# Tiles transposed by VectorE instead of TensorE in the experts and in two output stages, and VectorE's order changed in an attention stage

## The chip, the cores and the metric

The kernel runs on one core of a Trainium2 chip. The metric is the device time of one execution in microseconds (us), from start to end; less is better. The kernel before takes 2359.63 us, the median of 3 runs between 2356.37 and 2359.7 us. The engines of a core work in parallel, each through its own list of instructions in order, and wait for one another on semaphores: TensorE (PE: matrix products, PEld: its weight loads), VectorE (DVE), ScalarE (ACT), GpSimd (POOL) and SyncE (SP, which here issues DMAs). On-chip memory is SBUF (the tile called `arena`) and PSUM, into which TensorE writes (`banks`, 8 banks of 512 fp32 columns, 128 partitions each).

## The reference, cut to what matters

All arrays are fp32, with 1024 tokens of 1024 columns. Five parts follow one another:

```python
x = mla_swa_layer(x, ...)           # latent and window attention, ends in x + (...) @ w_out
x = fox_layer(x, ...)               # attention of 16 heads with forget gates:
    # h = rms_norm(x, g); z = h @ w_in -> q, k, v, f, gate
    # o = causal softmax attention with decay
    # x + (o * silu(gate)) @ w_out
x = rms_norm(x, g_final)
x = layer_norm(alpha * x + hybrid_mixer(x, ...))
x = layer_norm(alpha * x + memory_cross_attention(x, mem, ...))
x = layer_norm(alpha * x + grouped_moe(x, ...))
```

`grouped_moe` sends each token to 2 of 16 experts of its best group:

```python
scores = sigmoid(xt @ router_w)     # best group of 4 experts, the 2 best experts in it
hb = silu(xb @ w_gate[e]) * (xb @ w_up[e])      # xb: the rows of expert e, 1024 wide
yb = hb @ w_down[e]                             # 256 -> 1024
y = (gate * yb[dest]).sum(1)
```

## The kernel before, in words

TensorE contracts over partitions, so whatever a product reads on its left must lie with the contracted columns on partitions. After each layer a tile of 128 tokens by 1024 columns has to be transposed: "turned". Before, every turn is 8 TensorE instructions (line 175, called by `turn_tile`), each a 128x128 block, into two PSUM banks; ScalarE copies one bank to SBUF and VectorE the other.

**The output stages of layers 1 and 2** (`out1`, `out2`: the class `PairStep` with sq true; `pe_out_pairs`, `act_pairs_rms`, `dve_pairs_rms`, `pool_pairs`). They multiply by w_out, add to x, take the root-mean-square norm and turn the result. Tiles are handled in four pairs p with seven half-size products each (a Strassen-like scheme; 4 matmuls of 512 columns each). The seven products rotate over four PSUM banks; VectorE's additions 1 to 6 (`dve_pair`, lines 1417 to 1435) and one copy of ScalarE (`act_pair_first`) empty them, so product i of the rotation waits for the addition four products earlier. GpSimd adds too (lines 1500 to 1508) and makes the left operands of the next pair (`pool_left_pair`, lines 1469 to 1477). Tiles 2p-2 and 2p-1 are turned after products 1 and 3 of pair p, tiles 6 and 7 at the end. `out2` begins with pair 1. A turn waits until the two banks of the turn before are copied out (`ht_a` counts ScalarE's copies, `ht_v` VectorE's).

**The fox stage** (`pe_fox`, `act_fox`, `dve_fox`, `pool_fox`) has 16 units u, two per pair of heads. Odd units are the longer ones. A unit holds scores, largest values, exponentials, sums and weighted values, and beside them the seven products of a quad (`pe_quad`, `dve_quad`), which project the next heads' q, k, v and gates. The products alternate between two PSUM banks, and product 4 waits for `dve_quad(u, 2)`, line 1826. `dve_fox_gate` (line 1871) multiplies gates, in odd units only. `dve_fox_out` takes the reciprocal of the sums (line 2100) and multiplies twice (lines 2108 and 2111). VectorE's list is the order of the code in `dve_fox`.

**The experts** (`pe_moe`, `act_moe`, `dve_moe`, `pool_moe`, `sp_moe`). There are 17 items x: 16 experts and one spare block in the middle. GpSimd gathers 128 rows from x_scratch into one of four buffers (`gather`, line 3568); 21 blocks are gathered, 17 "m" and 4 "s" (shared by four experts, 32 rows each). Each block is turned into one of six buffers XT. For item x TensorE makes gate and up (64 matmuls of up to 160 columns, "up" below) into banks 0 and 1, then turns block x+1 through banks 4 and 5, then makes the down projection of item x-1 (4 matmuls of 512 columns, and 16 or more for an "s" block after each fourth expert) into banks 2, 3 or 6, 7. ScalarE takes tanh (line 3848), VectorE finishes the hidden values (lines 3882 and 3889), and half of a down projection goes out through each of them (lines 3862 and 3902). GpSimd adds these rows in DRAM (`pool_put`, line 3675). When 16 of 21 have landed (`all_put`), SyncE loads the last down weights and all the tokens again, and ScalarE and VectorE do the last norm on 13 units of 128 rows (lines 3612 to 3626). Weights come by one DMA per item, in four buffers, three items ahead.

The two lines with which a turn sets the order are

```python
P.wait_ge(ht_a, st.a + t)           # pe_pair_turn, output stages
P.wait_ge(ht_v, st.v + t)
```

## Time and profile before

| what | us |
|---|---|
| median of 3 runs (lowest, highest) | 2359.63 (2356.37, 2359.7) |
| the profiled execution's own time | 2361.24 |
| its span (first to last instruction) | 2359.9 |
| PE busy | 2270.2 (96%) |
| DVE busy | 1274.5 (54%) |
| ACT busy | 599.0 (25%) |
| POOL busy | 725.3 (31%) |

The output stage of layer 1 lies at about 524 to 622 us of the span, the fox stage at 630 to 1217, the output stage of layer 2 at 1226 to 1322, the experts from 2095 to the end. In a row of the timeline stand the start, the length, the engine, the line, the operation, its operands, the number merged into the row, and in brackets how long the engine stood idle before it and which engine and line ended that. "Forms" keep shapes apart: 128x256 is 128 partitions by 256 elements. TensorE's granted clock (PEclk) is 1.00 nearly everywhere; at the beginning of the experts, after the router, it is lower for some 40 us.

### The profile page before, as it was taken

How to read it: one execution, taken by the hardware profiler on the slowest of the kernel's cores; microseconds unless marked ns; L12 is line 12 of the kernel's file. 1: busy time of each engine (PE TensorE's matmuls, PEld its weight loads, DVE VectorE, ACT ScalarE, POOL GpSimd, SP SyncE). 2: the span in 40 equal slices, each digit the busy share in tenths (PEclk: the TensorE clock that was granted, in tenths of full speed). 3: DMA queues.
4: the chain of work that ended last, by engine and by line, in shares of the span. 5: the costliest groups of instructions: out<-in, count | busy, mean ns of one | idle time of the engine just before them, and what ended most of it. 6: DMA issues, size and time to landing. Idle time of an engine off the chain costs nothing.

```text
span 2359.9 us, 25622 instructions
## 1 busy us (share of the span) xinstructions
PE 2270.2 (96%) x9497; PEld 1310.6 (56%) x9497; DVE 1274.5 (54%) x2585; ACT 599.0 (25%) x1373; POOL 725.3 (31%) x565
## 2 busy tenths in 40 slices
PE   8899999999999999999999999999999999969996
PEld 4677656764444444444444566664464464457884
DVE  4544424554577787787773556666641254652217
ACT  2344433331223223323321211112110031111115
POOL 1000000026456565556455000003652006512215
PEclk9999999999999999999999999999999999979998
DMA  7000210032011101101125410112253022287976
GB/s 241 1 1 1 90 36 1 1 109 82 35 36 36 34 20 37 30 25 36 48 78 151 112 36 14 45 36 83 87 187 107 0 72 101 100 294 232 313 248 266
DMA packets 134971, 204.35 MB, mean 87 GB/s; under 512 B 17480, under 2 KB 75720, under 8 KB 134840
## 3 DMA queue, kind: packets, MB, share of 16 engines
q1 hardware_dynamic: 127208, 183.61, 23.2%
q0 software_dynamic: 6768, 18.80, 2.9%
q8 instruction: 78, 1.28, 0.2%
q14 instruction: 53, 0.43, 0.1%
q10 hardware_dynamic: 864, 0.22, 0.0%
HBM read 172.26 MB, written 36.19 MB: 88 GB/s over the span
## 4 chain that ended last, share of the span: by engine, by line
PE 83%; DVE 8%; issue 3%; POOL 3%; DMA 1%; ACT 1%; SPq 0%; POOLq 0%; DVEq 0%; ACTq 0%
PE banks L172 78%; PE banks L175 5%; DVE arena L2100 1%; DVE arena L2044 1%; DVE arena L2060 1%; DMA arena<-x_scratch 1%; POOL arena L1474 1%; POOL arena L1492 0%; DVE arena L931 0%; POOL arena L1469 0%; DVE arena L2108 0%; POOL arena L1475 0%; DVE arena L3621 0%; POOL arena L260 0%; DMA x_scratch<-arena,slots 0%
## 5 line engine op out<-in xcount | busy, mean ns | idle before, releaser
L172 PE MATMUL banks<-arena 128*128 128x512 f32 (+13 forms) x8203 | 2150.0, 452 | 48.3 <-DVE arena L483 10.3
L172 PEld LDWEIGHTS banks<-arena 128*128 128x128 f32 (+4 forms) x8203 | 1177.2, 183 | 951.2 <-issue 841.9
L260 POOL TENSOR_TENSOR arena<-arena 128x1 f32<-128x1 f32 (+1 forms) x93 | 78.7, 846 | 452.5 <-DVE arena L2727 310.1
L2191 POOL TENSOR_TENSOR arena<-arena 128x512 f32<-128x512 f32 (+3 forms) x160 | 162.7, 1019 | 131.8 <-issue 70.9
L175 PE MATMUL banks<-arena 128*128 128x128 f32 (+2 forms) x1200 | 172.4, 277 | 21.8 <-DMA arena<-x_scratch,slots 6.6
L1469 POOL TENSOR_TENSOR arena<-arena 128x512 f32<-128x512 f32 x4 | 9.3, 2321 | 574.2 <-PE banks L175 455.1
L175 PEld LDWEIGHTS banks<-arena 128*128 128x128 f32 (+2 forms) x1200 | 138.2, 141 | 66.1 <-issue 53.9
L2060 DVE TENSOR_TENSOR arena<-arena 128x512 f32<-128x512 f32 (+3 forms) x160 | 122.4, 824 | 24.8 <-ACT arena L1981 24.8
L2092 DVE TENSOR_TENSOR arena<-arena,banks 128x512 f32<-128x512 f32 (+4 forms) x160 | 89.7, 626 | 13.6 <-ACT banks L1999 13.6
L1989 ACT ACTIVATE arena<-arena 128x512 f32<-128x512 f32 (+4 forms) x160 | 81.4, 575 | 35.8 <-DVE arena L2092 34.6
L2177 POOL PARTITION_ALL_REDUCE arena<-arena x32 | 58.8, 1879 | 97.8 <-issue 82.7
L1999 ACT ACTIVATE banks<-arena 128x512 f32<-128x512 f32 x32 | 19.2, 602 | 249.9 <-POOL arena L2177 249.9
L2044 DVE SCALAR_TENSOR_TENSOR arena<-banks,arena 128x512 f32<-128x512 f32 (+3 forms) x128 | 61.4, 540 | 34.9 <-PE banks L172 34.9
L931 DVE TENSOR_REDUCE arena<-banks 128x1 f32<-128x128 f32 (+7 forms) x64 | 48.1, 757 | 39.2 <-PE banks L172 38.7
L916 ACT ACTIVATE arena<-banks,arena 128x128 f32<-128x128 f32 (+7 forms) x64 | 47.3, 740 | 77.7 <-DVE arena L931 50.4
L3568 POOL DMA_INDIRECT arena<-x_scratch,slots x21 | 21.9, 1045 | 105.3 <-PE banks L175 93.3
L1139 DVE SCALAR_TENSOR_TENSOR arena<-arena,banks 128x256 f32<-128x256 f32 (+1 forms) x64 | 22.9, 399 | 57.5 <-PE banks L172 57.5
L1217 ACT ACTIVATE arena<-banks 128x512 f32<-128x512 f32 x32 | 19.0, 595 | 136.1 <-PE banks L175 136.0
L2100 DVE RECIPROCAL arena<-banks 128x512 f32<-128x512 f32 x15 | 50.2, 3346 | 4.9 <-PE banks L172 4.9
L1106 ACT ACTIVATE arena<-arena 128x256 f32<-128x256 f32 (+1 forms) x64 | 31.1, 487 | 55.9 <-DVE arena L1148 55.9
L2759 DVE SCALAR_TENSOR_TENSOR arena<-banks,arena 128x128 f32<-128x128 f32 x32 | 9.2, 288 | 66.5 <-ACT arena L2681 66.5
L3675 POOL DMA_INDIRECT x_scratch<-arena,slots x16 | 25.4, 1586 | 59.3 <-DVE arena L3902 49.8
(349 smaller groups left out, 1795.6 us busy)
## 6 DMA issues: line engine op xcount, KB each, us to landing
arena<-in_w_gate_up_dram SPq DMA_DIRECT2D x17, 2048.0 KB, 11.3
x_scratch<-arena SPq DMA_DIRECT2D x40, 512.0 KB, 2.9
arena<-in_w_down_dram SPq DMA_DIRECT2D x17, 1024.0 KB, 12.5
arena<-in_o_w_in_dram SPq DMA_DIRECT2D x32, 512.0 KB, 5.4
arena<-x_scratch SPq DMA_DIRECT2D x32, 512.0 KB, 6.0
arena<-in_x_dram SPq DMA_DIRECT2D x16, 512.0 KB, 7.3
arena<-in_w_in_dram SPq DMA_DIRECT2D x16, 512.0 KB, 7.1
arena<-in_w_xkv_dram SPq DMA_DIRECT2D x4, 2048.0 KB, 11.3
```

Source lines behind the costliest of these rows:

```text
L172: return pe.matmul(o, a, b, start=start, stop=stop)
L175: return pe.transpose(o, a, ident)
L260: return pool.tensor_tensor(y, v, mhalf[:, 0:v.shape[1]], ALU.pow)
L916: act.activation(mla.weights(s, h)[:, 0:n], bank(2 * h, 2)[:, 0:n], ACT.Exp, bias=a8[:, h:h + 1], accum_out=a8[:, 2 + h:3 + h]).then_inc(e ...
L931: vec.tensor_reduce(a8[:, h:h + 1], bank(2 * h, 2)[:, 0:n], AXX, MAX, negate=True).then_inc(mx_done.sem, 1)
L1989: act.activation(w, w, ACT.Exp).then_inc(st_exp.sem, 1)
L2044: vec.scalar_tensor_tensor(sx(g, h, b, lo)[:, 0, :], fox_bank(key)[:, lo:512], NLK[:, b, 2 * p + h:2 * p + h + 1], MKT[:, 0:512 - lo], ADD ...
L2060: m = vec.tensor_tensor(mr, sx(g, h, 0, 0)[:, 0, :] if g and b == 1 else mr, s, MAX)
L2092: vec.tensor_tensor(w, w, tiled(bank(4 + h)[:, lo:512], 1).to_broadcast([128, n, 512 - lo]), ADD).then_inc(st_moved.sem, 1)
L2100: vec.reciprocal(RC, fox_bank(("d", u))).then_inc(ring_v.sem, 1)
L2177: pool.partition_all_reduce(ML[h], MR[h], 128, bass.bass_isa.ReduceOp.max).then_inc(m_known.sem, 1)
L2191: m = pool.tensor_tensor(su, sx(g, h, 0, 0)[:, 0, :] if g and c == 1 else su, s, ADD)
```

## The change

1. In `out1` and `out2`, tiles 0, 2 and 4 are turned by VectorE (`dve_tile_turn`): 16 transposes, each of eight 32x32 blocks (32 partitions, 256 elements), from the normed tile straight to its place in SBUF, in three portions before additions 1, 2 and 3 of the pair. TensorE's 8 instructions, ScalarE's copy and VectorE's copy of these tiles go. `by_pe` names the tiles that TensorE still turns, and the waits count by it.
2. In the experts, every block but the first two ("m" 0, "s" 0) is turned by VectorE (`dve_moe_turn`), 16 transposes in one piece, after the hidden values of item x and for item x+2; block "m" 1 before the slot gates are reduced. TensorE's, ScalarE's and VectorE's parts of the old turn go. Gate and up use banks 0, 1 and 4, 5 by turns, and item x waits for the hidden values of x-2 (before x-1). Seven blocks are gathered at first (before six); a gather waits for VectorE's turn four blocks earlier.
3. In the fox's odd units `dve_quad(u, 2)` stands right behind the reciprocal, ahead of the two multiplications, and the second gate multiplication stands at the unit's end.

```diff
@@ PairStep, act_out_squares
+                self.by_pe = (1, 3, 5, 6, 7) if sq else tuple(range(NT))
-            C.wait_ge(x_turned, st.turn + 2 * i - 2)
+            if i >= 2 and i - 2 in st.by_pe:
+                C.wait_ge(x_turned, st.turn_n(i - 2) + 2)
+            elif i >= 2:
+                C.wait_ge(ht_v, st.v + i - 1)
@@ pe_pair_turn, pe_out_pairs
-            P.wait_ge(ht_a, st.a + t)
-            P.wait_ge(ht_v, st.v + t)
+            P.wait_ge(ht_a, st.a_n(t))
+            P.wait_ge(ht_v, st.v + max([i + 1 for i in st.by_pe if i < t], default=0))
-                    if p and i == 1:
+                    if p and i == 1 and 2 * p - 2 in st.by_pe:
                         pe_pair_turn(st, 2 * p - 2)
@@ dve_pairs_rms
+        def dve_tile_turn(st, t, quarters):
+            if t < 0:
+                return
+            V.wait_ge(xn_done, st.xn + t + 1)
+            for a in quarters:
+                for q in range(4):
+                    at = 128 * t + 32 * a
+                    m = vec.transpose(HT[32 * q:32 * q + 32, :, at:at + 32],
+                                      XN[t % 2][32 * a:32 * a + 32, :].rearrange("p (k q c) -> p k q c", q=4, c=32)[:, :, q, :])
+                if a == 3:
+                    m.then_inc(ht_v.sem, 1)
             for p in range(st.first, 4):
+                dve_tile_turn(st, 2 * p - 2, (0,))
                 dve_pair(st, p, 1)
+                dve_tile_turn(st, 2 * p - 2, (1,))
                 dve_pair(st, p, 2)
-                if p:
-                    dve_turned(st, 2 * p - 2)
+                dve_tile_turn(st, 2 * p - 2, (2, 3))
                 dve_pair(st, p, 3)
@@ dve_fox_out, dve_fox
                 vec.reciprocal(RC, fox_bank(("d", u))).then_inc(ring_v.sem, 1)
+                if u % 2 == 0 and u + 1 < QUADS:
+                    dve_quad(u + 1, 2)
                 fox_emptied(V, ("d", u))
...
-                    for n in range(2):
-                        dve_fox_gate(u // 2, n)
+                    dve_fox_gate(u // 2, 0)
                 if u:
                     dve_fox_out(u - 1)
                 if u < QUADS:
-                    dve_quad(u, 2)
+                    if u % 2 == 0:
+                        dve_quad(u, 2)
                     dve_quad(u, 3)
...
+                if u % 2:
+                    dve_fox_gate(u // 2, 1)
@@ experts
+            dve_moe_turn(2)
             V.wait_ge(r_gs, 1)
-        TURNS = {n_: [("m", n_ + 1)] for n_ in range(ITEMS - 1)}
+        TURNS = {n_: [("m", n_ + 2)] for n_ in range(ITEMS - 2)}
         TURNS_IN = {2: ("s", 1), 7: ("s", 2), 11: ("s", 3)}
@@ gather
-            G.wait_ge(xg_turned, 2 * (j - 3))
+            if j < 6:
+                G.wait_ge(xg_turned, 2 * (j - 3))
+            else:
+                G.wait_ge(xt_v, j - 3)
@@ pe_moe
-                    P.wait_ge(xt_a, need)
+                    P.wait_ge(xt_a, 2)
                     P.wait_ge(xt_v, need)
-                    P.wait_ge(ht_done, x)
+                    P.wait_ge(ht_done, x - 1)
-                        gb = bank(m_ // 2)[:, NS * (m_ % 2):NS * (m_ % 2) + w]
+                        gb = bank(up_bank(x) + m_ // 2)[:, NS * (m_ % 2):NS * (m_ % 2) + w]
-                for b in TURNS.get(x, []):
-                    pe_moe_turn(TURNED.index(b))
@@ dve_moe
+        def dve_moe_turn(j):
+            kind, x = TURNED[j]
+            xg = XG[j % 4]
+            V.wait_ge(d_xg[j % 4], 16 * (j // 4 + 1))
+            for a in range(4):
+                y = FIRST[x] + a if kind == "s" else x
+                lo = 128 if kind == "s" else 32 * a
+                V.wait_ge(gu_done, y - 5)
+                if y % 6 > 3:
+                    V.wait_ge(gs_done, 1)
+                for q in range(4):
+                    m = vec.transpose(XT[y % 6][32 * q:32 * q + 32, :, lo:lo + 32],
+                                      xg[32 * a:32 * a + 32, :].rearrange("p (k q c) -> p k q c", q=4, c=32)[:, :, q, :])
+            m.then_inc(xt_v.sem, 1)
                 for j in turns_in(x):
-                    dve_moe_turned(j)
+                    dve_moe_turn(j)
```

TensorE's list at the beginning of the experts, before (the 96-column matmuls are the slot gates; `rows_landed` are the gathers, `hidden` the hidden values):

```order
 L172 MATMUL banks<-arena 128x96 [waits slot_gate_row]
 L172 MATMUL banks<-arena 128x96 x15
-L175 MATMUL banks<-arena 128x128 [waits rows_landed_2,slot_gates_known]
-L175 MATMUL banks<-arena 128x128 x7
-L172 MATMUL banks<-arena 128x160 [waits rows_out_by_dve,hidden,rows_out_by_act,weights_2_landed]
+L172 MATMUL banks<-arena 128x160 [waits rows_out_by_dve,weights_2_landed,slot_gates_known]
 L172 MATMUL banks<-arena 128x160 x31
```

The turn of block "m" 1 is gone here, and up of item 1 waits for the slot gates itself.

VectorE's list for one item of the experts, after (3917 and 3924 are the hidden values, 3937 the output of the down projection before it):

```order
L3917 SCALAR_TENSOR_TENSOR arena<-arena,banks 128x320 [waits gate_tanh]
L3924 SCALAR_TENSOR_TENSOR arena<-arena,banks 128x320 [waits up_projected,vector_step]
L3904 STREAM_TRANSPOSE arena<-arena 32x8x32 [waits rows_landed_0]
L3904 STREAM_TRANSPOSE arena<-arena 32x8x32 x15
L3937 TENSOR_SCALAR arena<-banks,arena 128x512 [waits down_projected]
```

Where one 512-element copy stood, 16 transposes stand now, ahead of the output of the down projection.

VectorE's list in the fox's first odd unit, before:

```order
L1824 SCALAR_TENSOR_TENSOR arena<-banks,arena 128x512 [waits latents_squared,latents_projected]
L1871 SCALAR_TENSOR_TENSOR arena<-arena 128x512 [waits turned_weights_by_act] x2
L2100 RECIPROCAL arena<-banks 128x512 [waits scores]
L2108 TENSOR_TENSOR arena<-arena 128x512 [waits window_gates_by_sums,row_max]
L2111 TENSOR_TENSOR arena<-arena,banks 128x512 [waits vector_step,weighted_values]
L1826 SCALAR_TENSOR_TENSOR arena<-banks,arena 128x512 [waits latents_projected]
L1829 SCALAR_TENSOR_TENSOR arena<-banks,arena 128x512 [waits latents_variance,latents_projected]
```

and after (1838, 1840 and 1843 are additions 1, 2 and 3, 1885 the gate, 2114 the reciprocal):

```order
L1838 SCALAR_TENSOR_TENSOR arena<-banks,arena 128x512 [waits latents_squared,latents_projected]
L1885 SCALAR_TENSOR_TENSOR arena<-arena 128x512 [waits turned_weights_by_act]
L2114 RECIPROCAL arena<-banks 128x512 [waits scores]
L1840 SCALAR_TENSOR_TENSOR arena<-banks,arena 128x512 [waits latents_projected]
L2124 TENSOR_TENSOR arena<-arena 128x512 [waits window_gates_by_sums,row_max]
L2127 TENSOR_TENSOR arena<-arena,banks 128x512 [waits vector_step,weighted_values]
L1843 SCALAR_TENSOR_TENSOR arena<-banks,arena 128x512 [waits latents_variance,latents_projected]
```

Addition 2 has moved ahead of three instructions, one gate multiplication and the two multiplications of the output.

## Rows read from the trace of the kernel before

**Rows 1.** The page: the chain that ended last, share of the span by engine.

```profile
PE 83%; DVE 8%; issue 3%; POOL 3%; DMA 1%; ACT 1%; SPq 0%; POOLq 0%; DVEq 0%; ACTq 0%
```

**Rows 2.** Timeline of PE, experts: the first turn, and a plain one later.

```profile
2111.93 1.10 PE L175 MATMUL banks<-arena 128*128 128x128 f32 x8 [0.35 <-DVE arena L3506]
2114.01 8.93 PE L172 MATMUL banks<-arena 128*128 128x160 f32 x64 [0.99 <-DVE arena L3832]
...
2192.44 1.04 PE L175 MATMUL banks<-arena 128*128 128x128 f32 x8
2193.31 12.29 PE L172 MATMUL banks<-arena 128*128 128x512 f32 x72
```

**Rows 3.** Timeline, all engines, around item 13 of the experts.

```profile
2287.43 1.04 PE L175 MATMUL banks<-arena 128*128 128x128 f32 x8
2287.70 0.49 DVE L3889 SCALAR_TENSOR_TENSOR arena<-arena,banks 128x320 f32<-128x320 f32 x1 [3.46 <-PE banks L172]
2291.94 0.75 DVE L3902 TENSOR_SCALAR arena<-banks,arena 128x512 f32<-128x512 f32 x1 [2.75 <-PE banks L172]
2295.54 0.75 DVE L3902 TENSOR_SCALAR arena<-banks,arena 128x512 f32<-128x512 f32 x1 [2.85 <-PE banks L172]
2297.11 1.55 POOL L3675 DMA_INDIRECT x_scratch<-arena,slots  x1 [2.04 <-DVE arena L3902]
```

**Rows 4.** The chain that ended last, from 2297 us (start, length, what).

```profile
2297.11 5.48 DMA x_scratch<-arena,slots
...
2306.99 19.36 DMA arena<-x_scratch
```

**Rows 5.** Windows: engines' busy us and counts, PE clock, DMA share, GB/s.

```profile
2111.90:2287.50 175.60, 174.58 (x1121) 145.47 (x1122) 35.32 (x66) 25.42 (x52) 37.83 (x29) 1.00 0.88 280
```

**Rows 6.** Groups by form, VectorE: busy us, mean ns of one | idle before.

```profile
L3193 DVE TENSOR_SCALAR arena<-arena 128x256 f32<-128x256 f32 x32 | 9.1, 349 | 0.3
L776 DVE COPY arena<-banks 128x256 f32<-128x256 f32 x12 | 5.0, 420 | 11.6 <-PE banks L175 11.6
L2055 DVE COPY arena<-arena 128x512 f32<-128x512 f32 x16 | 15.7, 1023 | 0.0
L2060 DVE TENSOR_TENSOR arena<-arena 128x256 f32<-128x256 f32 x32 | 23.2, 764 | 0.0
```

**Rows 7.** Timeline of layer 1's output stage, pair 1.

```profile
546.44 7.03 PE L172 MATMUL banks<-arena 128*128 128x512 f32 x16
546.74 2.28 DVE L1247 SCALAR_TENSOR_TENSOR arena<-arena 128x1024 f32<-128x1024 f32 x1 [0.92 <-POOL arena L260]
```

**Rows 8.** Timeline of layer 2's output stage, pair 1.

```profile
1232.57 4.51 POOL L1492 TENSOR_TENSOR arena<-arena 128x2048 f32<-128x2048 f32 x1
1232.63 5.53 DVE L1247 SCALAR_TENSOR_TENSOR arena<-arena 128x1024 f32<-128x1024 f32 x1 [3.63 <-POOL arena L260]
1240.59 0.68 DVE L1225 COPY arena<-banks 128x512 f32<-128x512 f32 x1
1241.37 1.06 PE L175 MATMUL banks<-arena 128*128 128x128 f32 x8 [2.33 <-issue]
```

**Rows 9.** Line 1826, who waited for it: us in total, times.

```profile
  PE banks L172: 8.1, 7
```

**Rows 10.** Timeline of the fox's unit 5, the longest of these waits.

```profile
842.34 3.34 DVE L2100 RECIPROCAL arena<-banks 128x512 f32<-128x512 f32 x1
848.03 0.68 DVE L1826 SCALAR_TENSOR_TENSOR arena<-banks,arena 128x512 f32<-128x512 f32 x1
848.77 56.48 PE L172 MATMUL banks<-arena 128*128 128x512 f32 x176 [2.39 <-DVE arena L1826]
853.67 0.68 DVE L1833 SCALAR_TENSOR_TENSOR arena<-arena,banks 128x512 f32<-128x512 f32 x1
```

**Rows 11.** Timeline: GpSimd's sums of unit 3, the reciprocal after them.

```profile
784.19 16.60 POOL L2191 TENSOR_TENSOR arena<-arena 128x512 f32<-128x512 f32 x14 [7.07 <-issue]
803.96 3.36 DVE L2100 RECIPROCAL arena<-banks 128x512 f32<-128x512 f32 x1 [0.80 <-PE banks L172]
```

More of the change, by code:

```diff
@@ L1259, in __init__ @@
                 self.half = None if sq else xn_half.block(1)
-                self.turn, self.a, self.v = x_turned.block(2 * NT), ht_a.block(NT), ht_v.block(NT)
+                self.by_pe = (1, 3, 5, 6, 7) if sq else tuple(range(NT))
+                self.turn, self.a, self.v = x_turned.block(2 * len(self.by_pe)), ht_a.block(len(self.by_pe)), ht_v.block(NT)
                 self.proj, self.res = proj_done.block(made), res_done.block(NT)
@@ L1268, in __init__, with turn_n, a_n @@
                 self.over = [(self.made, 7 * n), (self.p1_done, n), (self.passed, 5 * n), (self.added, 4 * n)]
+            def turn_n(self, t):
+                return self.turn + 2 * self.by_pe.index(t)
+            def a_n(self, t):
+                return self.a + len([i for i in self.by_pe if i < t])
             def weight(self, r, c):
@@ L3529, in program @@
         FIRST = [0, 4, 9, 13]
-        TURNS = {n_: [("m", n_ + 1)] for n_ in range(ITEMS - 1)}
+        TURNS = {n_: [("m", n_ + 2)] for n_ in range(ITEMS - 2)}
         TURNS_IN = {2: ("s", 1), 7: ("s", 2), 11: ("s", 3)}
-        TURNED = [("m", 0), ("s", 0)]
-        for n_ in range(ITEMS - 1):
+        TURNED = [("m", 0), ("s", 0), ("m", 1)]
+        for n_ in range(ITEMS - 2):
             TURNED += TURNS[n_] + ([TURNS_IN[n_]] if n_ in TURNS_IN else [])
@@ L3697, in pool_moe @@
             G.wait_ge(r_index, 1)
-            for j in range(6):
+            for j in range(7):
                 gather(j)
@@ L3774, in pe_moe_down @@
                                    k == 0, k == 1)
-                        if n == 0 and x + 1 in TURNS_IN:
-                            pe_moe_turn(TURNED.index(TURNS_IN[x + 1]))
                 else:
@@ L3785, in pe_moe_down, with up_bank @@
                 m.then_inc(dn_done.sem, 1)
+        def up_bank(x):
+            return 4 * (x % 2)
         def rows_of(x):
@@ L3847, in act_moe @@
                     C.wait_ge(ht_done, x - 1)
-                    act.activation(GEX[x % 2], bank(0)[:, 0:2 * NS], ACT.Tanh, scale=0.5).then_inc(ge_exp.sem, 1)
+                    act.activation(GEX[x % 2], bank(up_bank(x))[:, 0:2 * NS], ACT.Tanh, scale=0.5).then_inc(ge_exp.sem, 1)
                 for u in units_at(x, "gated"):
                     act_unit(u)
-                for j in turns_in(x):
-                    act_moe_turned(j)
                 for u in units_at(x, "turned"):
@@ L3881, in dve_moe @@
                     V.wait_ge(ge_exp, x + 1)
-                    vs(vec.scalar_tensor_tensor(ge, ge, 1.0, bank(0)[:, 0:2 * NS], ADD, MUL))
+                    vs(vec.scalar_tensor_tensor(ge, ge, 1.0, bank(up_bank(x))[:, 0:2 * NS], ADD, MUL))
                     vs.done()
```

25 lines of the change are left out of this document (9 added, 16 removed).

## The prediction, made before the changed kernel had run

> **What bounds the kernel now.** I read the chain that ended last first: 83% of it is TensorE and 8% VectorE [rows 1], so an instruction taken off TensorE is worth its own time wherever TensorE does not wait. Then TensorE's timeline in each of the four places the change touches. In the experts rows join without a gap; eight transposes hold TensorE from 2192.44 to 2193.31, 0.87 us [rows 2]. The windows say why VectorE is offered the work: between the first of these turns and item 13's it is busy 35.32 of 175.60 us, while TensorE is busy 174.58 [rows 5]. But the end of the chain is not TensorE's last product: it goes through the last row addition in DRAM (2297.11) and the token loads behind it, of which the last one took 19.36 us [rows 4]. What is saved behind that point saves nothing.
>
> **Price of one transpose.** The trace has none on VectorE. It moves 256 elements per partition. Nearest rows: 256 elements in SBUF cost 9.1/32 = 0.28 us back to back, a copy of 256 from PSUM 0.42 us, half of a 512-element SBUF copy beside GpSimd 1.023/2 = 0.51, and at the far end a two-input 256-element operation beside GpSimd 0.76 [rows 6]. I take 0.38, between the first two, because the transposes follow one another without a wait and GpSimd does little in the experts. A turn is 16 of them, 6.1 us; 4.5 at the low end, 12.2 at the high one.
>
> The Trainium skill ("VectorE: DVE Perf Modes", section "The three transpose paths") gives 311 ns for 128x128 bf16 on VectorE against 390 on TensorE, and its rules for authors say to use TensorE for 128x128 if PSUM will do. The trace has TensorE's fp32 block at 0.87/8 = 0.11 us in a row of eight. If the skill's figure holds per 128 elements, an estimate for 256 is 0.62 us, which would be my second rival below; if it holds per instruction, 5.0 us a turn.
>
> **Experts.** Nineteen TensorE turns go. Sixteen stand before item 13's products are done (2287.43 in rows 3). The first of them costs more than its own time, since item 1's products wait 0.99 for the copy, so from its start at 2111.93 to that of item 1's products at 2114.01 it holds TensorE for 2.08 us [rows 2]. The other fifteen give 15 x 0.87 = 13.05. Together 15.1 us.
>
> Hidden? Between 2111.9 and 2287.5 TensorE will need 175.6 - 15.1 = 160.5 us. VectorE needs 16 turns x 6.1 = 98 plus what stays: per item 0.49 + 0.49 + 0.75 = 1.73, for 13 items and three shared blocks about 25. 123 is below 160. Deadlines: item x's turn starts 0.76 us after its products end (2287.70 + 0.49 - 2287.43), and item x+2 needs it one item (13.0 - 0.87 = 12.1) plus one down projection (3.5) later, 15.6 us. One turn is ready at 6.9. Items 2, 7 and 11 turn two blocks: 13.0, still 2.6 early. The turn of "m" 1 before the slot gates runs beside item 0's 11 us of products. What is queued behind a turn on VectorE is the half of the down projection and with it GpSimd's addition. TensorE does not need that for a whole item, so it costs only at the end.
>
> The end: row addition 15 starts at 2297.11, 9.68 us after item 13's products. After the change, the hidden values are ready at 0.76, the turn ends at 6.9, copy 14 at 7.6, addition 14 is issued 0.8 later (as 2297.11 follows 2295.54 + 0.75), takes 1.55, and addition 15 starts at 10.3: 0.6 later against item 13 than now [rows 3]. Loads, ScalarE and VectorE follow from there as before, and the three turns behind item 13 give nothing. Experts: 15.1 - 0.6 = 14.5 us.
>
> **Output stage of layer 2.** Three turns, 2.6 us. Besides, TensorE stood 2.33 us before the turn of tile 1 (ended at 1241.37). The profile names no one, but the code does: it waited until VectorE had copied tile 0's bank (1240.59 + 0.68) [rows 8]. That copy is gone, the banks are free, and the normed tile 1 is there at 1232.63 + 5.53 = 1238.16. The turn starts at 1238.2 or so, since TensorE is through with products 2 and 3 then. 2.3 gained, 4.9 in all.
>
> **Output stage of layer 1.** Three turns, 2.6 us; TensorE has no other wait here. Cover: in pair 1 VectorE is free of the norm at 549.02 [rows 7]. With portions of 1.5, 1.5 and 3.0 us before additions 1, 2 and 3 (0.6 each) it ends addition 3 at 556.9; TensorE, 0.87 earlier than now, reaches the product that reuses addition 1's bank near 556 (addition 1 done at 551.1) and the one that reuses addition 3's near 563. Each has some 5 us left. If a transpose took 0.76, addition 3 would end near 563, and nothing of the cover would be left.
>
> **Fox.** TensorE waits 8.1 us in seven odd units for addition 2 (line 1826) [rows 9]. In unit 5 the reciprocal starts at 842.34 and addition 2 at 848.03. After the change one gate (0.6) is gone ahead of the reciprocal and both multiplications behind it: addition 2 starts at 842.34 - 0.6 + 3.34 = 845.1, 2.9 earlier, more than the 2.39 waited [rows 10]. In the units where the multiplications were not stretched the shift is 2.0, the waits at most 1.65. What is late next: additions 3 and 4 come only the gate's 0.6 us earlier. Now the second part of addition 4 ends at 854.35, and product 6 starts at 848.77 + 2 x 3.44 = 855.65. Then it would be 853.75 against 853.26, a new wait of 0.5 in this unit and none in the others. And GpSimd's sums of unit 3 end at 800.79, while TensorE's products on them begin about 1.75 us before the reciprocal at 803.96, so 1.4 us of slack [rows 11] against a shift of 1.65: 0.25 back, and 0.05 in unit 1. Fox: 8.1 - 0.8 = 7.3 us. Moving the gate to the unit's end meets VectorE idle there; cost 0. Bounds: 4.9, if the slack of unit 3 is all that any unit can use in full and half of it is lost, to 8.1.
>
> **Sum.** 14.5 + 4.9 + 2.6 + 7.3 = 29.3 us. The profiled execution took 2361.24 (span 2359.9), so 2331.9 by it; it stands 1.6 above the median of 2359.63, which gives 2330.3. I say 2331.
>
> **Rivals.**
> *Transposes of 0.51 us.* A turn is 8.2. VectorE then has 131 + 25 = 156 of 160.5 us: still covered in sum, but the double turns of items 2 and 11 are ready at 17.2 against 15.6, 1.6 late each, and addition 15 is 2.7 late instead of 0.6. Experts 15.1 - 3.2 - 2.7 = 9.2; time 2336. For it speaks the SBUF copy beside GpSimd [rows 6].
>
> *Transposes of 0.63 us and more: slower than before.* This is one queue, VectorE's in the experts. At 0.60 it needs 154 + 25 = 179 us where the old kernel took 175.6, and addition 15 is 4.1 late: experts 7.5 slower, the rest 14.8 faster, 2354. Each further 0.01 us costs 256 x 0.01 = 2.6 us, so from 0.63 the change loses; at the 0.76 of rows 6 it is 16 x 12.2 + 25 = 220, 45 more than before, 6.7 at the end, the output stages give nothing, and fox 7.3: 2404. Against it: single-input 256-element rows are half of that.
>
> *VectorE held by GpSimd in the output stages, or fox giving its gain back.* The norm of line 1247 took 5.53 us beside a 4.51 us addition of GpSimd and 2.28 us elsewhere [rows 7, 8]. If a transpose is held the same way, pair 1 of layer 2 loses about 4.2 us (5.53 less one portion) and the other five pairs about 1 each, which eats the 7.5 us of both stages: 2338. It speaks against it that additions reading PSUM keep their length beside GpSimd; which kind a transpose is, no row shows.
>
> *DMA becomes the bound of the experts.* Its share is 0.88 at TensorE's present pace [rows 5]; over 160.5 us the same bytes make 0.96. It is hidden unless the engines cannot go beyond 0.90; then the stretch takes 172, and the time is 2342. Weights are three items ahead, so a queue has room to grow: unlikely.
>
> **How the numbers follow.** Forecast 0.60, with its own range 2327 to 2335; transposes near 0.51 (up to 0.60) 0.15; held by GpSimd or fox back 0.13; DMA 0.04; loss 0.05; something that cancels all 0.03. The range must take in the second and third, so 2325 to 2344, which leaves out some 0.15. A change of 0.2% is 4.7 us, what a measurement can tell here. Faster 0.92, same 0.03, slower 0.05.
>
> **What would show it.** In the changed kernel's profile: a turn of about 6 us on VectorE, TensorE's rows in the experts joined at 12.1 us an item, none of its idle time ended by line 3904; between the end of item 13's products and the start of row addition 15 about 10.3 us; TensorE's waits for addition 2 in odd units near 0, with one of some 0.5 us for addition 4; the turn of tile 1 in layer 2 right behind the norm. I am wrong if a transpose is 0.5 us or more, if the fox's units do not shorten by their waits, or if TensorE waits for additions in the output stages.

## The result, and the profile after

The changed kernel takes 2348.04 us (median of 5 runs, 2345.9 to 2349.06), beside 2359.7 us for the kernel before. The ratio is 0.9948, 95% interval [0.9937, 0.9959]: it is 11.7 us faster. The forecast was 2331, 28.6 us faster, with a range from 2325 to 2344. The direction was right, the size not: the gain is two fifths of what was forecast, and the time lies outside the range.

The page of the changed kernel: the span, the busy times of the engines, the chain that ended last by engine and by line (to be laid beside [rows 1]), and the transposes of the experts.

```profile
span 2344.6 us, 25543 instructions
PE 2250.1 (96%) x9297; PEld 1287.0 (55%) x9297; DVE 1438.3 (61%) x2951; ACT 583.6 (25%) x1339; POOL 730.2 (31%) x565
PE 68%; DVE 13%; POOL 8%; issue 7%; ACT 2%; DMA 2%; SPq 0%; POOLq 0%; DVEq 0%; ACTq 0%
L3904 DVE STREAM_TRANSPOSE arena<-arena 32x256 f32<-32x256 f32 x304 | 132.4, 436 | 4.0
```

Two things stand there. A transpose takes 0.436 us, not 0.38. And the chain, which went over TensorE for 83% of the span [rows 1], now does so for 68%: VectorE has 13% and GpSimd 8%. Of the stages it left most in the fox: between 640 and 1180 us, line 172 of TensorE had 75.1% of the chain before and has 37.7% now, and GpSimd's sums, on which it did not lie before, have 11.5%.

The profiled execution itself took 2345.9 us, 15.3 less than the profiled one of before. I marked the starts of TensorE's turns and products at the stage boundaries in both traces and took the differences:

| stage | gain forecast | gain in the two traces |
|---|---|---|
| ahead of any edit | 0 | 1.0 |
| output stage of layer 1 | 2.6 | 1.8 |
| fox | 7.3 | -0.8 |
| output stage of layer 2 | 4.9 | 3.1 |
| mixer, up to the router | 0 | -1.7 |
| router to item 0 | 0 | 1.0 |
| item 0 to the products of item 13 | 15.1 | 14.9 |
| from there to the end | -0.6 | -4.0 |
| sum | 29.3 | 15.3 |

The rows with 1.0, -1.7 and 1.0 hold no edit of the change. They say how far two profiled executions lie apart by themselves, some 1 to 2 us in a stage, so no term of that size is read from one trace alone. The -1.7 is the granted clock of one short stretch. Here are the windows with columns span, TensorE, its loads, VectorE, ScalarE, GpSimd (busy us, instructions), then granted clock, DMA share and GB/s; first the changed kernel:

```profile
1364.00:1376.00 12.00, 10.13 (x29) 4.91 (x29) 3.34 (x13) 0.87 (x3) 0.00 (x0) 0.86 0.49 173
```

and the changed kernel without the fox's reordering (experiment 2), which runs the same code there:

```profile
1364.00:1376.00 12.00, 10.23 (x36) 5.48 (x37) 4.07 (x17) 1.59 (x4) 0.00 (x0) 1.00 0.48 172
```

0.86 against 1.00 at the same work: this loss is not the change's.

The 14.9 hold such a piece too, with the other sign. TensorE's same 80 matmuls at the start of the experts, before and in the changed kernel:

```profile
2100.18 11.39 PE L172 MATMUL banks<-arena 128*128 128x160 f32 x80 [1.07 <-DVE arena L3827]
2095.74 9.65 PE L172 MATMUL banks<-arena 128*128 128x160 f32 x80 [1.07 <-DVE arena L3848]
```

The granted clock over item 0's products was 0.83 before (a mean over stretches at its lower and at its full level) and 1.00 here, so 1.7 of the 14.9 are the clock and not the turns. In experiment 3, where it was 0.80, the same stretch gains 12.6.

**The fox.** The waits for addition 2 [rows 9] are gone, all seven, as forecast. TensorE's waits in the fox of the changed kernel:

```profile
PE banks L172 <- DVE arena L1849: 3.6, 7, 0.8
PE banks L172 <- DVE arena L1847: 3.2, 4, 1.1
PE banks L172 <- DVE arena L2058: 1.1, 3, 0.5
```

In their place stand waits for addition 5 (line 1849), for the second part of addition 4 (line 1847), and for the scores' move out of the bank (line 2058): 7.9 us against 8.1. A piece of the changed kernel's chain in one unit (start, us, what):

```profile
709.05 1.06 ACT arena L2003
710.13 1.28 POOL arena L2209
727.26 1.29 POOL arena L1861
729.88 1.22 POOL arena L1864
732.68 5.89 issue
738.57 1.81 POOL arena L2195
740.41 0.61 ACT banks L2013
```

From 710 to 740 the chain is GpSimd's list and nothing else: the 14 sums from 710.13 on, the left operands of the next product from 727.26, then 5.89 us in which GpSimd shows nothing although it waits for nobody, then the all-reduce. That is 30.3 of the 71.7 us to the next such sums, at 781.86; the rest of the loop goes over VectorE and, for 12.5 us, TensorE.

**The output stage of layer 2.** TensorE, GpSimd and VectorE of the changed kernel in pair 1:

```profile
1236.46 1.09 PE L175 MATMUL banks<-arena 128*128 128x128 f32 x8 [0.22 <-DVE arena L1241]
1241.35 3.59 DVE L1445 STREAM_TRANSPOSE arena<-arena 32x256 f32<-32x256 f32 x8
1244.97 0.69 DVE L1425 TENSOR_TENSOR arena<-arena,banks 128x512 f32<-128x512 f32 x1
1245.73 1.27 POOL L1521 TENSOR_TENSOR arena<-arena 128x512 f32<-128x512 f32 x1 [2.50 <-DVE arena L1425]
1254.55 1.26 POOL L1491 TENSOR_TENSOR arena<-arena 128x512 f32<-128x512 f32 x1
1255.96 6.25 PE L172 MATMUL banks<-arena 128*128 128x512 f32 x14 [1.25 <-POOL arena L1491]
```

The wait of 2.33 before tile 1's turn is down to 0.22, and the turn stands at 1236.46 instead of 1241.37 [rows 8]; 2.0 of this the trace had at unit 15's turn in the fox already. But the third addition (line 1425) is behind a portion of eight transposes, GpSimd waits 2.50 for it, its list is late by so much, and TensorE waits 1.25 for the last left operand of the next pair. In layer 1 the same operand costs 0.6.

**The end.** VectorE of the changed kernel from the double turn of item 11 on:

```profile
2244.10 0.49 DVE L3924 SCALAR_TENSOR_TENSOR arena<-arena,banks 128x320 f32<-128x320 f32 x1 [3.37 <-PE banks L172]
2244.51 14.38 DVE L3904 STREAM_TRANSPOSE arena<-arena 32x256 f32<-32x256 f32 x32
2258.92 0.75 DVE L3937 TENSOR_SCALAR arena<-banks,arena 128x512 f32<-128x512 f32 x1
2260.51 7.17 DVE L3904 STREAM_TRANSPOSE arena<-arena 32x256 f32<-32x256 f32 x16
2269.29 7.17 DVE L3904 STREAM_TRANSPOSE arena<-arena 32x256 f32<-32x256 f32 x16
2276.50 1.41 DVE L3937 TENSOR_SCALAR arena<-banks,arena 128x512 f32<-128x512 f32 x2
```

From 2244.10 to 2277.91 VectorE has no idle time. The double turn put it behind, and each later item asks 8.8 us of it where TensorE takes 12.1. Item 13's products end at 2268.08, where the down projection behind them begins:

```profile
2268.08 7.17 PE L172 MATMUL banks<-arena 128*128 128x512 f32 x40
```

VectorE is then still 0.5 us late. The turn of 2269.29 starts 1.2 us behind the products (0.7 where VectorE had been idle) and ends 8.4 behind them, and behind it stand both copies that the last row additions wait for. GpSimd's row additions 14 and 15, and the pieces of the chain behind them:

```profile
2278.07 1.56 POOL L3697 DMA_INDIRECT x_scratch<-arena,slots  x1 [7.22 <-DVE arena L3937]
2279.93 1.56 POOL L3697 DMA_INDIRECT x_scratch<-arena,slots  x1 [0.31 <-issue]
2279.93 6.09 DMA x_scratch<-arena,slots
2290.18 20.87 DMA arena<-x_scratch
```

Addition 15 starts 11.85 us behind item 13's products instead of 9.68 [rows 3]. It lands in 6.09 against 5.48, and the last token load takes 20.87 against 19.36 [rows 4]. Four items earlier a double turn cost TensorE itself something, the one wait of any size that the change adds up to item 13 (another, of 4.8 us at 2316.64, lies off the chain that ended last):

```profile
2191.89 14.39 DVE L3904 STREAM_TRANSPOSE arena<-arena 32x256 f32<-32x256 f32 x32
2206.31 0.75 DVE L3937 TENSOR_SCALAR arena<-banks,arena 128x512 f32<-128x512 f32 x1
2207.21 65.04 PE L172 MATMUL banks<-arena 128*32 128x512 f32 x396 [1.82 <-DVE arena L3937]
```

### The profile page after: what moved, and what is told of

Same layout as the page of the kernel before. It is cut to its first block, busy times and chain, and to the rows that moved or that the text cites. A ratio compares the mean times of both kernels' runs of the same rounds, so it can differ in the third digit from the quotient of the medians.

```text
span 2344.6 us, 25543 instructions
## 1 busy us (share of the span) xinstructions
PE 2250.1 (96%) x9297; PEld 1287.0 (55%) x9297; DVE 1438.3 (61%) x2951; ACT 583.6 (25%) x1339; POOL 730.2 (31%) x565
## 3 DMA queue, kind: packets, MB, share of 16 engines
q8 instruction: 76, 1.25, 0.2%
## 4 chain that ended last, share of the span: by engine, by line
PE 68%; DVE 13%; POOL 8%; issue 7%; ACT 2%; DMA 2%; SPq 0%; POOLq 0%; DVEq 0%; ACTq 0%
PE banks L172 64%; PE banks L175 4%; POOL arena L2209 3%; DVE arena L3904 2%; DVE arena L2106 2%; DVE arena L2058 1%; DMA arena<-x_scratch 1%; DVE arena L2074 1%; POOL arena L1488 1%; DVE arena L2114 1%; POOL arena L1489 0%; POOL arena L1483 0%; POOL arena L1506 0%; POOL arena L1491 0%; DVE arena L931 0%
## 5 line engine op out<-in xcount | busy, mean ns | idle before, releaser
L175 PE MATMUL banks<-arena 128*128 128x128 f32 (+1 forms) x1000 | 146.3, 278 | 19.3 <-DMA arena<-x_scratch,slots 6.5
L175 PEld LDWEIGHTS banks<-arena 128*128 128x128 f32 (+1 forms) x1000 | 114.8, 141 | 58.5 <-issue 45.8
L2074 DVE TENSOR_TENSOR arena<-arena 128x512 f32<-128x512 f32 (+3 forms) x160 | 128.3, 863 | 23.6 <-ACT arena L1995 23.6
L3904 DVE STREAM_TRANSPOSE arena<-arena 32x256 f32<-32x256 f32 x304 | 132.4, 436 | 4.0
L1241 DVE SCALAR_TENSOR_TENSOR arena<-arena 128x1024 f32<-128x1024 f32 x16 | 33.6, 2103 | 22.3 <-POOL arena L260 22.3
```

Source lines behind the costliest of these rows:

```text
L175: return pe.transpose(o, a, ident)
L2074: m = vec.tensor_tensor(mr, sx(g, h, 0, 0)[:, 0, :] if g and b == 1 else mr, s, MAX)
L3904: m = vec.transpose(XT[y % 6][32 * q:32 * q + 32, :, lo:lo + 32], xg[32 * a:32 * a + 32, :].rearrange("p (k q c) -> p k q c", q=4, c=32)[: ...
```

## The experiments

Twelve kernels ran, each timed against the kernel before on the same chip; the first four ran together, so did the next four and the last four. The words "theory A" and "rival" stand for something else in each group, and each expectation says what.

### 1. The fox's reordering alone

```
 # dve_fox_out, behind the reciprocal
+                if u % 2 == 0 and u + 1 < QUADS:
+                    dve_quad(u + 1, 2)
 # dve_fox
-                    for n in range(2):
-                        dve_fox_gate(u // 2, n)
+                    dve_fox_gate(u // 2, 0)
...
-                    dve_quad(u, 2)
+                    if u % 2 == 0:
+                        dve_quad(u, 2)
...
+                if u % 2:
+                    dve_fox_gate(u // 2, 1)
```

> Only the reordering of VectorE's list in the fox's odd units is made. Prediction's theory (the 8.1 us that TensorE waited for addition 2 are its own and come back): 7.3 us faster, 2352.4, the two-unit period shorter by each wait. Rival (GpSimd's list, from the sums of an odd unit through the left operands to the next largest values, is full; its two-unit period of some 70.4 us sets the pace once VectorE no longer does): fox stage within 1 us of before, 2359 to 2361, with new waits of TensorE of 0.3 to 1.1 us for additions 4 or 5 (lines 1833 to 1835 of before) in nearly every unit.

Measured: 2364.7 us beside 2360.42, ratio 1.002 [1.0011, 1.003]. The reordering alone makes the kernel slower, by some 4 us. The waits of TensorE in its trace are those of the changed kernel, under the line numbers of this one:

```profile
PE banks L172 <- DVE arena L1835: 4.2, 7, 0.8
PE banks L172 <- DVE arena L1833: 3.0, 5, 0.9
```

So the 7.3 us forecast for the fox did not get lost in an interplay with the other edits. The loss of 4 us is more than either theory had, and it need not lie in the fox. The profiled execution is 2.2 longer than that of before, and 1.8 of them lie behind the fox's last unit, between TensorE's turns at 1184.31 and 1233.83. The granted clock there was 0.57 from 1184 to 1192 against 1.00 before, and experiments 4 (fox in its old order) and 6 show the same (0.57 and 0.60).

### 2. The change without the reordering

The changed kernel with the lines above undone.

> The whole change but the fox reordering. If the reordering gave its 7.3 us and something else took them, this runs 7.3 us slower than the full change, 2355. If GpSimd's list holds the fox stage, this is as fast as the full change or up to 1 us faster, 2347 to 2348, with TensorE's seven waits for addition 2 back in the trace, some 8 us.

Measured: 2346.52 us, ratio 0.9941 [0.9928, 0.9955]. The interval overlaps that of the full change; the medians have it 1.5 us faster. TensorE's waits for addition 2 are back, 6.4 us. Together with experiment 1: the reordering gives nothing, on either base.

### 3. The experts' turns alone

The kernel before with the experts' part of the change.

> Only the experts part. Forecast term 14.5 us (2345.2). By the trace of the full change: 14.4 us are gained up to item 13's products, and 3 to 3.5 us of it are lost behind them (a turn is 7.2 us, so row addition 15 starts 11.3 us after them where it was 9.7, and lands and loads later): 2348 to 2350, so 10 to 12 us faster than before.

Measured: 2351.83 us beside 2360.42, ratio 0.9967 [0.9955, 0.9979]: 8 us (5 to 11) where 14.5 were forecast, and less than the 10 to 12 expected from the changed kernel's trace. Its own trace adds up: 12.6 gained up to item 13's products, with the clock as before, and 4.1 lost behind them.

### 4. The output stages alone

The kernel before with `dve_tile_turn` and what goes with it.

> Only the two output stages. Forecast terms 2.6 + 4.9 = 7.5 us (2352). By the trace of the full change 1.8 + 3.1 = 4.9 (2354.8), because TensorE waits 0.6 and 1.3 us for GpSimd's left operands of pair 2, which is now earlier than GpSimd; and up to 1.7 us may go again in the mixer, where TensorE's granted clock was 0.69 for 5 us, if this dip belongs to the change and not to one execution.

Measured: 2356.1 us beside 2360.42, ratio 0.9984 [0.9975, 0.9993]: 4 us (1.7 to 5.9) where 7.5 were forecast. The two parts together make 12.9 us, and experiment 2, which is both, 13.9. The stages do not disturb each other, and what is missing is missing in each of them.

### 5 and 6. The reordering in two halves

Experiment 5 moves addition 2 only (the first and the third hunk above), experiment 6 the second multiplication of the gates only:

```
 # 6, dve_fox
-                    for n in range(2):
-                        dve_fox_gate(u // 2, n)
+                    dve_fox_gate(u // 2, 0)
...
                     dve_quad(u, 6)
+                if u % 2:
+                    dve_fox_gate(u // 2, 1)
```

> Half of the fox's reordering: in the odd units addition 2 is issued right behind the reciprocal of the unit before, but both multiplications of the gates stay where they were, ahead of it. Nothing else is changed. Theory A (the fox's pace is set by GpSimd's full list, and what costs is the second multiplication, which at the unit's end stands on VectorE ahead of the maxima of the next unit, for which GpSimd's all-reduce waits): this half delays nothing that GpSimd needs by more than 0.6 us, so the time is within 0.1% of before (ratio 0.998 to 1.001). Theory B (the fox's waits were real gain, and only the late gate spoils it): addition 2 comes 1.7 to 2.3 us earlier in seven units, 5 to 7 us faster, ratio 0.997 to 0.998. Theory C (the output delayed by addition 2 costs): ratio 1.002, as the whole reordering.

> The other half of the reordering: in the odd units the second multiplication of the gates is issued behind addition 6, at the unit's end, and addition 2 stays behind the output, where it was. Nothing else is changed. Theory A (at the unit's end it stands ahead of the maxima that GpSimd's all-reduce waits for): slower by about 4 us, ratio 1.001 to 1.003, as the whole reordering (1.002). Theory B (the same, beside a real gain of the other half): slower by more than the whole, ratio 1.003 to 1.005. Theory C (it is the place of addition 2 that costs): this half alone is 0.6 us earlier for additions 2 to 6 in seven units, 0 to 4 us faster, ratio 0.998 to 1.0.

Measured: addition 2 alone 2360.73 us beside 2362.37, ratio 0.9992 [0.9981, 1.0002]; the gate alone 2363.58, ratio 1.0005 [0.9996, 1.0013]. Neither can be told from the kernel before. For experiment 5 that is theory A's number, and theory B, that the waits were a real gain which only the late gate spoils, falls: addition 2 came early and nothing came of it. The wait came back elsewhere: TensorE waits 8.0 us in experiment 5, now for additions 4 and 5 and the scores' move, and its chain in the fox (640 to 1180 us) has no piece of GpSimd. For experiment 6 the number of theory A (1.001 to 1.003) and that of theory C (0.998 to 1.0) each overlap the interval in part. The halves sum to about -0.4 us and the whole is +4.3, but the intervals of the halves together are some 3 us wide to each side. Whether either move costs anything by itself is not settled.

### 7 and 8. GpSimd lightened, without and with the reordering

```
 # pool_left
-            gs(pool.tensor_tensor(e[0], w[1][0], w[1][1], ADD))
+            c = slice(0, 4 if n < 2 else 1)
+            gs(pool.tensor_tensor(e[0][:, c], w[1][0][:, c], w[1][1][:, c], ADD))
 # and the same [:, c] on the three instructions behind it
```

> The kernel before, with the left operands that GpSimd makes for the pair products of the fox computed from the third product on over a quarter of their columns only (its four additions and subtractions a unit on 128 columns in place of 512). The rest is unchanged. It takes about 3.8 us a unit off GpSimd's list, some 7.6 us in two units. Theory A (GpSimd's list sets the pace of the fox together with TensorE's): some of TensorE's waits for addition 2 go by themselves, the kernel is 3 to 8 us faster, ratio 0.9965 to 0.9987. Rival (TensorE and VectorE's order alone set it): within 0.1% of before.

> The same lightened GpSimd as in the run before this one (left operands over a quarter of their columns from the third product on), with the whole reordering of the fox's odd units: addition 2 behind the reciprocal, the second multiplication at the unit's end. To be read against that run. Theory A (GpSimd's full list took the reordering's gain): with room on GpSimd the reordering gives what TensorE waits for addition 2, 3 to 7 us less than the lightened kernel without it. Rival (the reordering costs TensorE by VectorE's own order, whatever GpSimd does): 3 to 5 us more than the lightened kernel without it, as on the full kernel (4.3).

Measured: 4617.19 us and 4616.36 us. These times can't be used. The two kernels leave out three quarters of those columns, so the values that reach the router are others, and behind the experts, whose first item starts at 2091.05 as usual, a second path runs to the end that the kernel takes only when a flag asks for it (`with nc.If(more == 1)`). I had not thought of that. What stands ahead of the router runs the same instructions whatever the values are, and there the traces can be read. TensorE's only waits for VectorE in the fox of experiment 7, where those for addition 2 had been 8.1 us:

```profile
PE banks L172 <- DVE arena L2045: 0.8, 1, 0.8
PE banks L172 <- DVE arena L2112: 0.8, 1, 0.8
```

Those for addition 2 are gone, in VectorE's old order, by less work on GpSimd. GpSimd's waits in the same run:

```profile
POOL arena L2178 <- DVE arena L2061: 59.5, 7, 9.8
POOL arena L2192 <- ACT arena L1990: 58.8, 8, 7.6
POOL arena L2178 <- PE banks L172: 29.7, 5, 6.1
```

and in the kernel before:

```profile
POOL arena L2177 <- issue: 82.7, 14, 6.1
POOL arena L2177 <- DVE arena L2060: 9.2, 1, 9.2
```

Before, the idle time ahead of the all-reduce is nearly all "issue", 5.9 us each time, and GpSimd waited for no other engine that the profile names. Lightened, it waits for VectorE and TensorE. The fox, from TensorE's turn in unit 1 to that in unit 15, takes 492.25 us before, 493.51 in experiment 1, 493.04 in the changed kernel, and 484.11 and 484.22 in experiments 7 and 8, with 69.50 us for every two units. So the reordering changes nothing when GpSimd has room either, and the 3 to 7 us that theory A of experiment 8 expected of it are missed. The 8 us go with GpSimd's work. They need not go through GpSimd's own list: VectorE is faster in experiment 7 too. The largest values, the same instructions in both, before and in experiment 7:

```profile
L2060 DVE TENSOR_TENSOR arena<-arena 128x512 f32<-128x512 f32 (+3 forms) x160 | 122.4, 824 | 24.8 <-ACT arena L1981 24.8
L2061 DVE TENSOR_TENSOR arena<-arena 128x512 f32<-128x512 f32 (+3 forms) x160 | 88.7, 615 | 23.9 <-ACT arena L1982 23.8
```

### 9 and 10. A shorter copy on GpSimd, without and with the reordering

This edit computes the same as the kernel before:

```
 # pool_fox
-                                    gs(pool.tensor_copy(su, s))
+                                    gs(pool.tensor_copy(su[:, 0:128], s[:, 0:128]))
...
-                            m = pool.tensor_tensor(su, sx(g, h, 0, 0)[:, 0, :] if g and c == 1 else su, s, ADD)
+                            m = pool.tensor_tensor(su, sx(g, h, 0, 0)[:, 0, lo:512] if c == 1 else su, s, ADD)
```

> The kernel before with one edit in GpSimd's list, which computes the same: in the even units the sums' first block is copied over 128 columns in place of 512, and the second block's addition reads the first block for the rest. VectorE's and TensorE's orders are those of before. It takes two copies of 0.6 to 1.1 us down to about 0.2 in every two units, 0.8 to 1.5 us off GpSimd's list. Theory A (GpSimd's list, 70.4 us for two units, sets the pace above TensorE's 69.5): the periods shrink to about 69.6, TensorE's waits for addition 2 fall from 8.1 to 3 us or less, 4 to 7 us faster, ratio 0.997 to 0.998. Rival (VectorE's order or the tile's chain sets the pace, or the time goes by GpSimd's hold on VectorE): within 0.1% of before.

> The same shorter copy in GpSimd's list as in the run before this one, with the whole reordering of the fox's odd units (addition 2 behind the reciprocal, second multiplication at the unit's end). Theory A (GpSimd sets the pace): the same time as the shorter copy alone, within 2 us: what the reordering moves has no effect once TensorE is the bound. Rival (the reordering has a cost of its own on VectorE): 3 to 5 us more than the shorter copy alone.

Measured: 2356.18 us beside 2359.57, ratio 0.9988 [0.9979, 0.9997], and 2356.66 us, ratio 0.9987 [0.9978, 0.9996]. The reordering has no effect here: 0.5 us. The gain of the shorter copy is 3.4 us by the medians, 2.8 by the ratio, below the 4 to 7 expected; on top of the reordering (4.3 slower alone) the same copy is worth 7 to 8. The group of the copy in the kernel before:

```profile
L2187 POOL COPY arena<-arena 128x512 f32<-128x512 f32 x16 | 13.0, 810 | 15.0 <-ACT arena L1989 15.0
```

and in experiment 9:

```profile
L2187 POOL COPY arena<-arena 128x128 f32<-128x128 f32 x16 | 5.1, 318 | 18.2 <-ACT arena L1989 18.2
```

7.9 us less on GpSimd, and TensorE's waits for addition 2 fall from 8.1 to this:

```profile
PE banks L172 <- DVE arena L1826: 2.5, 2, 2.1
```

The fox from unit 1 to unit 15, read as above, takes 488.04 us in experiment 9, 484.82 in experiment 10 and 487.66 in experiment 12, all with the shorter copy. In the five traces with the full copy and the old order it takes 489.95 to 495.14 (before, experiments 2, 3, 4 and 11). The single periods are no steady 70.3: in experiment 2, with the full copy, five periods from all-reduce to all-reduce (771.93 to 1119.71) take 69.6 each, and in the kernel before (773.13 to 1124.43) 70.3. One pair of traces would not carry this reading; the timed runs and the eight traces together do.

That GpSimd has room in experiment 9 is seen where it begins the left operands:

```profile
L1847 POOL TENSOR_TENSOR arena<-arena 128x512 f32<-128x512 f32 x14 | 19.0, 1360 | 9.6 <-DMA arena<-in_o_w_in_dram 9.6
```

It is there before its weights and waits 9.6 us for them, 1.6 before. The gaps ahead of the all-reduces keep their 5.9 us; that every second one is now put down to VectorE says no more than that the maxima end within it.

### 11. Turns behind the copies of the down projection

Experiment 2 with one more edit:

```
 # dve_moe
+                late = turns_in(x)[-1:] if 0 < x < 14 else []
...
-                    dve_moe_turn(j)
+                    if j not in late:
+                        dve_moe_turn(j)
 # behind the copies of the item's down projection
+                for j in late:
+                    dve_moe_turn(j)
```

> The changed kernel without the fox's reordering (the run e2), and in the experts one more edit: for the items 1 to 13 the last of an item's turns is issued on VectorE behind the copies of the item's down projection instead of ahead of them. To be read against e2 (ratio 0.9941). Theory A (the end is set by the row additions, which VectorE's turn of 7.2 us holds up): addition 15 starts 9 to 10 us after item 13's products instead of 11.3, TensorE's wait of 1.8 behind item 7's double turn is gone, 2 to 3.5 us faster than e2, ratio 0.9925 to 0.9935. Rival (the end is set by the token loads behind, 20.9 us, whenever the additions start): as e2, ratio 0.994.

Measured: 2339.41 us, ratio 0.9912 [0.9896, 0.9928]; experiment 2 had 0.9941. That is some 7 us less, twice what was expected. The end of item 13's products, the last copy, row addition 15 and its place in the chain:

```profile
2265.62 6.74 PE L172 MATMUL banks<-arena 128*128 128x512 f32 x36
2272.86 0.75 DVE L3935 TENSOR_SCALAR arena<-banks,arena 128x512 f32<-128x512 f32 x1 [2.85 <-PE banks L172]
2274.43 1.56 POOL L3693 DMA_INDIRECT x_scratch<-arena,slots  x1 [2.04 <-DVE arena L3935]
```

Experiment 2:

```profile
2268.84 7.17 PE L172 MATMUL banks<-arena 128*128 128x512 f32 x40
2277.24 1.42 DVE arena L3933 x2
2280.68 1.56 POOL L3693 DMA_INDIRECT x_scratch<-arena,slots  x1 [0.30 <-issue]
```

The copy now waits for TensorE and not behind a turn, and the addition starts 6.25 us earlier. 2.4 of these the two executions have already at the start of item 0 (2092.44 against 2094.86), where both have run the same code; 0.8 come up to item 13's products, where the wait of 1.8 behind item 7's double turn is gone but item 0 ran slower (11.77 us for its 80 matmuls against 11.45) and small waits were added; and 3.0 are the turn that stood ahead of the last copies: addition 15 starts 8.8 us behind the products, even less than the 9 to 10 expected, against 11.8. The rival (the token loads set the end, whenever the additions start) falls.

### 12. All that helps, together

Experiment 11 with the shorter copy of experiment 9, the fox in its old order.

> All that should help together: transposes on VectorE in experts and output stages, turns behind the copies as in e11, the shorter copy of e9 in GpSimd's list, the fox's order as before. The gains of e9 and e11 lie in different stages and should add: if both hold, 4 to 7 us below e11, ratio 0.990 to 0.992. If the fox gives nothing, as e11.

Measured: 2336.05 us (2334.66 to 2337.1), ratio 0.9899 [0.9883, 0.9916], 23.5 us below the kernel before and twice the gain of the change. It is 3.4 us below experiment 11, the same 3.4 as experiment 9 gave on the kernel before, and less than the 4 to 7 expected.

## Why the prediction was wrong, step by step

**The fox: 7.3 forecast, nothing measured. This is the step that failed.** It read the seven waits for addition 2 [rows 9] as a cost of VectorE's order, and took the time at which addition 2 could start as the time at which TensorE would go on. The arithmetic came out: all seven waits vanished. But the same time came back at the next results (7.9 us), with addition 2 moved alone as with both moves (8.0 in experiment 5), so the place of addition 2 did not set the pace. What did is shown as far as this: it goes with GpSimd's work. TensorE alone needs 69.5 us for two units (experiments 7 and 8); the fox of before is 8.1 us longer than that of experiment 7, as much as TensorE had waited. Less work on GpSimd removes the waits in VectorE's old order (experiment 7) or most of them (experiment 9), and then the time is the same with the reordering and without it (experiments 7 to 10). The prediction had looked for "what is late next" in VectorE's additions. It had GpSimd's sums in hand [rows 11], but asked only whether their end was in time for one product, and not how much room GpSimd has in two units, where it shows nothing for 5.9 us ahead of each pair of all-reduces.

Not shown is the way in which GpSimd's work sets the pace. One way is its own list: in the changed kernel the chain goes over GpSimd's sums. The other is its hold on VectorE. Before, the chain in the fox has no piece of GpSimd, and none in experiment 5; it goes over TensorE and VectorE, and VectorE's largest values take 0.82 us each before, 0.76 in experiment 9 and 0.62 in experiment 7. Every edit that lightened GpSimd did both. Open too is why the reordering alone costs 4 us. Its fox is 1.3 us longer in the trace, where traces with the same fox differ by 5 us, and 1.8 lie in a stretch of lower granted clock behind it.

**The price of a transpose: 0.38 taken, 0.436 measured.** It lay between the value taken and the first rival's 0.51, below the 0.62 estimated beside them. A turn is 7.17 us instead of 6.1. That VectorE has room in sum was right: 14.9 of 15.1 us came. But this is in part luck, for 1.7 of them are the clock in item 0, and 1.8 were lost behind item 7's double turn.

**The end: 0.6 forecast, 4.0 measured.** Here the mechanism was right and the term too small. Addition 15 came 2.2 later against the products, not 0.6: the turn ahead of its copy takes 7.17 us and not 6.1, and VectorE still carried 0.5 from item 11's double turn, which the prediction had only asked to be ready in time for TensorE. Most of the rest are 0.6 in its landing and 1.5 in the load behind, which the prediction took over unchanged from before; why they are longer no run tells. The prediction also wrote of the copies behind the turns that TensorE does not need them for a whole item, so that "it costs only at the end". Behind item 7's double turn it did, 1.8 us. Experiment 11 prices the order as a whole: with the copies ahead of the turn the kernel gains 7 us more by the medians, some 4 of it in the places named.

**The output stages: 7.5 forecast, about 4 measured, 4.9 in the trace.** The three turns of each and the wait ahead of tile 1's turn came as worked out. Missed was GpSimd again: its list between the pairs waits for VectorE's third addition, which stands behind the portion of eight transposes, and TensorE waits for the left operands, 1.25 us in layer 2 and 0.6 in layer 1. The prediction had counted when TensorE needs the banks of additions 1 and 3, and not who else waits for them.

**The rivals.** The third (held by GpSimd, or the fox giving its gain back, 2338, chance 0.13) was nearest in mechanism, though its time was 10 us short. Its second half came true in full; its first did not: the transposes of the output stages take 0.435 us each, as in the experts:

```profile
L1445 DVE STREAM_TRANSPOSE arena<-arena 32x256 f32<-32x256 f32 x96 | 41.8, 435 | 1.5
```

The range missed because the rivals were priced one at a time. The fox, the end and the output stages fell short together: 8.1, 3.4 and 2.6 us. DMA did not become a bound: its share was 0.91 to 0.98 between 2100 and 2250 and TensorE's rows joined.

## What to carry to other kernels

When the leading engine waits a little in every period, the wait names the result that came last, not what sets the pace. Ask what comes next on every engine, with the idle time that another engine shows as "issue" counted as taken. The cheapest test is an edit that takes work off the other engine and leaves the leader's order alone; if the waits vanish with it, moving the awaited result would only have renamed them. When work is given to an engine that is nearly as fast as the leader, look for the results that others wait for, and put them ahead of the added work. Where gains in several stages rest on the same assumption, here that VectorE has slack and no one else waits for it, price them as one risk and not as several.

## What the runs showed of the hardware

A transpose of 32 partitions by 256 fp32 elements in SBUF takes VectorE 0.436 us, one every 0.448, and it keeps that time in the output stages (0.435), where GpSimd works beside it and a norm over 1024 elements was seen at 5.52 us instead of 2.28. A pair of all-reduces over the partitions on GpSimd is busy for 3.6 us (up to 4.1), but in at least 5.5 us ahead of it, mostly 5.7 to 6.3, GpSimd shows nothing, in all fourteen traces, also where it waits for no one. Of the 7 us behind it, part may be a wait for ScalarE. GpSimd's 512-element additions took 1.27 us in the output stages and 1.3 to 1.8 in the fox.
